# Sixteen conditioning tiles of the first output projection used in four batches inside its body, and the first heads' split done inside the last pair's iteration

**Profile.** One profiled execution on the slowest core, in us unless ns is written; L12 is line 12 of the kernel. 1 busy time (PEld: TensorE's weight loads), 2 busy tenths in 40 slices (PEclk: granted clock), 3 DMA queues, 4 the chain that ended last, 5 costly groups with the idle time before them and its releaser, 6 DMA issues.

```text
span 3182.1 us, 66481 instructions
## 1 busy us (share of the span) xinstructions
PE 3072.0 (97%) x26988; PEld 2866.9 (90%) x26988; DVE 1756.4 (55%) x2470; ACT 1304.4 (41%) x1701; POOL 304.3 (10%) x290
## 2 busy tenths in 40 slices
PE   6899999998999999999999899999999999999998
PEld 3688989887899999999999788987989999999998
DVE  2377777664644444444445666656474454444446
ACT  1355555542443333333333544444354343343433
POOL 0022221111300000000001311101130000000000
PEclk8899999999999999999999999999999999999999
DMA  9998777788687677676675765665445555555552
GB/s 340 317 307 258 256 247 253 252 274 275 214 275 251 196 243 232 213 252 212 227 257 179 245 222 151 213 225 192 139 134 166 166 166 166 166 166 166 166 166 77
DMA packets 541641, 685.67 MB, mean 215 GB/s; under 512 B 22225, under 2 KB 469257, under 8 KB 541065
## 3 DMA queue, kind: packets, MB, share of 16 engines
q1 hardware_dynamic: 484402, 625.43, 60.5%
q10 hardware_dynamic: 56960, 56.21, 5.3%
HBM read 650.88 MB, written 30.67 MB: 214 GB/s over the span
## 4 chain that ended last, share of the span: by engine, by line
PE 86%; DVE 5%; DMA 5%; ACT 2%; issue 2%; ACTq 0%; SPq 0%; DVEq 0%; POOL 0%; POOLq 0%
PE main L543 26%; PE main L545 25%; PE main L544 25%; PE bank L555 4%; DMA raw<-in_w_ada 2%; DMA gl_s<-in_state_gla 1%; PE bank L679 1%; DMA raw<-in_hg_w_out 1%; DVE w_lo L1817 1%; DMA raw<-in_hg_w_in 1%; ACT w_hi L1244 1%; DVE z L2298 0%; DVE z L2302 0%; DVE hg_s L2072 0%; PE bank L1122 0%
## 5 line engine op out<-in xcount | busy, mean ns | idle before, releaser
L1817 DVE TENSOR_TENSOR w_lo<-raw,w_hi 128x1024 fp32r<-128x1024 f32 x804 | 994.3, 1237 | 1213.8 <-ACT w_hi L1244 1210.1
L1244 ACT ACTIVATE w_hi<-raw 128x1024 fp32r<-128x1024 f32 x804 | 850.4, 1059 | 1562.4 <-PE main L545 1458.6
L543 PE MATMUL main<-a_hi,w_hi 128*128 128x288 f32 x4272 | 1297.5, 304 | 27.8 <-DVE a_lo L2332 16.3
L545 PE MATMUL main<-a_hi,w_lo 128*128 128x288 f32 x4272 | 1266.1, 296 | 0.0
L544 PE MATMUL main<-a_lo,w_hi 128*128 128x288 f32 x4272 | 1265.3, 296 | 0.0
L543 PEld LDWEIGHTS main<-a_hi,w_hi 128*128 128x128 f32 x4272 | 808.6, 189 | 70.2 <-issue 36.1
L544 PEld LDWEIGHTS main<-a_lo,w_hi 128*128 128x128 f32 x4272 | 808.4, 189 | 4.4 <-issue 1.7
L545 PEld LDWEIGHTS main<-a_hi,w_lo 128*128 128x128 f32 x4272 | 808.7, 189 | 0.0
L543 PE MATMUL main<-act_hi,w_hi 128*128 128x288 f32 x2048 | 606.3, 296 | 0.0
L545 PE MATMUL main<-act_hi,w_lo 128*128 128x288 f32 x2048 | 604.9, 295 | 0.0
L544 PE MATMUL main<-act_lo,w_hi 128*128 128x288 f32 x2048 | 601.9, 294 | 0.0
(11 more groups left out here) (317 smaller groups left out, 2017.6 us busy)
## 6 DMA issues: line engine op xcount, KB each, us to landing
raw<-in_w_ada SPq DMA_DIRECT2D x384, 512.0 KB, 6.5
raw<-in_w_up SPq DMA_DIRECT2D x256, 512.0 KB, 3.8
raw<-in_w_down SPq DMA_DIRECT2D x256, 512.0 KB, 3.4
raw<-in_hg_w_in SPq DMA_DIRECT2D x128, 512.0 KB, 6.5
raw<-in_gla_w_in SPq DMA_DIRECT2D x100, 512.0 KB, 3.8
raw<-in_hg_w_out SPq DMA_DIRECT2D x32, 512.0 KB, 4.8
gl_s<-in_state_gla ACTq DMA_DIRECT2D x32, 512.0 KB, 5.9
out_new_gla_sample<-gl_s ACTq DMA_DIRECT2D x32, 512.0 KB, 4.9
```

Of the source, the lines that this page charges most:

```text
L543: mm(out, hi, x_hi[:, kb, :], start=kb == 0, stop=False)
L545: last = mm(out, lo, x_hi[:, kb, :], start=False, stop=kb == KB - 1)
L1244: F(w_hi[:, st.split_slot(g)].rearrange("p k n -> p (k n)"), raw[:, slot, :], ACT.Copy).then_inc(hi_ready, 1)
L1817: V.tensor_tensor(w_lo[:, s].rearrange("p k n -> p (k n)"), raw[:, slot, :], w_hi[:, s].rearrange("p k n -> p (k n)").bitcast(F32), ALU.su ...
```

**Starting point.**

| what | value |
|---|---|
| time, median of 3 runs | 3181.95 us (3180.92 to 3183.24) |
| the profiled execution's own time | 3183.87 us |
| its span in the profile | 3182.1 us |
| mean granted TensorE clock | 0.983 |
| TensorE matmul (PE) busy | 3072.0 us, 97% |
| TensorE weight load (PEld) busy | 2866.9 us, 90% |
| VectorE (DVE) busy | 1756.4 us, 55% |
| ScalarE (ACT) busy | 1304.4 us, 41% |
| DMA, mean | 215 GB/s, 685.67 MB |
| chain that ended last | PE 86%, DVE 5%, DMA 5%, ACT 2%, issue 2% |

**Task.**

```python
cs = jax.nn.silu(c)
for l in range(DEPTH):
    mod = (cs @ w_ada[l] + b_ada[l])[:, None, :]
    sh1, sc1, g1, sh2, sc2, g2 = jnp.split(mod, 6, axis=-1)
    h = x * (1.0 + sc1) + sh1
    ...
        y, s = hgrn2_mixer(h, hg_w_in[j], hg_lb[j], hg_norm_w[j], hg_w_out[j], s_hg[j])
    ...
    x = layer_norm(ALPHA * x + (1.0 + g1) * y, ln_w[l, 0], ln_b[l, 0])
    h = x * (1.0 + sc2) + sh2
    y = jnp.square(jax.nn.relu(h @ w_up[l])) @ w_down[l]
    x = layer_norm(ALPHA * x + (1.0 + g2) * y, ln_w[l, 1], ln_b[l, 1])

def hgrn2_mixer(h, w_in, lb, norm_w, w_out, s0):
    ...
    o, s = gated_linear_recurrence(...)
    o = head_rms_norm(o, ...).reshape(B, T, HG_DIM) * jax.nn.silu(g)
    return o @ w_out, s
```

**Patch.** Of the 32 conditioning tiles of the stage, the first 16 stay in its head (4, 4, 6 and 2 tiles in steps 0 to 3) and the other 16 are used ahead of the products 11, 13, 15 and 17, four at a time. The two groups are summed in two banks (b5 and b6) where they were the two halves of b5, and each is copied, turned and added to `mod` by itself; so there is one more copy, turn and update, and later counts go up by one. The split of the first four feature blocks of `o` (`oh`, `ol`) is done in steps 13 and 14 of the last pair's iteration and no longer after its last step. In ScalarE's order of work, `hg_turned` and `hg_read_out` of the second head come before the cast of tile 5, and the second `hg_rstd` before the cast of tile 7; the copy of the conditioning sums comes before the cast of tile 8.

```diff
--- before.py
+++ after.py
@@ -173,14 +173,14 @@
 for step in range(3, 64):
     MLP_OPENING += [("a", i) for i in range(32) if step == max(6 * (i // 4), 3)] + first_weights(step + 3, min(step + 4, 64))
 HG = Stage(None, HG_PAIRS, 16, {3: 3, 4: 3, 5: 3, 6: 3, 7: 4}, "AVAV", lead=4 * KB, opening=HG_OPENING)
-HGO = Stage(HG, 1, 32, {0: 4, 1: 6, 2: 10, 3: 8, 4: 4}, emptied_by="V" * 8)
+HGO = Stage(HG, 1, 32, {0: 4, 1: 4, 2: 6, 3: 2, 11: 4, 13: 4, 15: 4, 17: 4}, emptied_by="V" * 8)
 MLP0 = Stage(HGO, 4, 64, {s: 4 for s in range(0, 48, 6)}, "A" * 8 + "V" * 8, lead=KB, opening=MLP_OPENING)
 LOW = Stage(MLP0, 1, 4, {0: 8, 1: 2, 2: 3, 3: 3}, emptied_by="A")
 GLA = Stage(LOW, GLA_HEADS, 24, emptied_by="AAAAVV")
 GLO = Stage(GLA, 1, 32, emptied_by="V" * 8)
 MLP1 = Stage(GLO, 4, 64, emptied_by="A" * 8 + "V" * 8)
 
-ADA_HG, ADA_HGO, ADA_LN0, ADA_MLP0, ADA_LOW = 5, 13, 14, 15, 19
+ADA_HG, ADA_HGO, ADA_HGO2, ADA_LN0, ADA_MLP0, ADA_LOW = 5, 13, 14, 15, 16, 20
 
 OUT_ORDER = PAIRED + [(p, t) for p in range(2, 8) for t in range(4)]
 OUT_DONE = [6, 7] + [4 * p + 3 for p in range(2, 8)]
@@ -876,7 +876,7 @@
             if first == 0:
                 pe.wait_ge(H["level_read"], 9 * HG_PAIRS - 1)
             for i in range(first, last):
-                ada(HGO, 0, i, i % KB, b5, 256 * (i // KB), i % KB == 0)
+                ada(HGO, 0, i, i % KB, (b5, b6)[i // KB], 0, i % KB == 0)
 
         def hgo_product(s, between=None, apart=False):
             p, t = OUT_ORDER[s]
@@ -890,26 +890,28 @@
             hgo_product(0, lambda: hg_level(pn, 7, False))
             hgo_fill(0, 4)
             hg_level(pn, 8, False)
-            hgo_product(1, lambda: [hgo_fill(4, 8), hg_turn(pn, 0), hg_sample_turn(pn)])
-            hgo_fill(8, 10)
+            hgo_product(1, lambda: [hgo_fill(4, 6), hg_turn(pn, 0), hg_sample_turn(pn)])
+            hgo_fill(6, 8)
             hg_turn(pn, 1)
             hg_read_out(pn)
-            hgo_product(2, lambda: [hgo_fill(10, 18), hg_out_head(pn, 0)])
-            hgo_fill(18, 20)
+            hgo_product(2, lambda: [hgo_fill(8, 11), hg_out_head(pn, 0)])
+            hgo_fill(11, 14)
             hg_sum(pn, 0)
             hg_prompt_state(pn)
-            hgo_product(3, lambda: [hgo_fill(20, 24), hg_out_head(pn, 1)])
-            hgo_fill(24, 28)
-            hg_sum(pn, 1)
-            hgo_product(4, lambda: hgo_fill(28, 32))
+            hgo_product(3, lambda: [hgo_fill(14, 16), hg_out_head(pn, 1)])
+            hgo_product(4, lambda: hg_sum(pn, 1))
             hgo_product(5)
             pe.wait_ge(H["o_read"], 2 * HG_PAIRS)
-            ada_turn(ADA_HGO, [b7[:, i * P:(i + 1) * P] for i in range(4)], hg["ada"])
+            ada_turn(ADA_HGO, [b7[:, i * P:(i + 1) * P] for i in range(2)], hg["ada"])
             hgo_product(6)
             for x in range(4):
                 hg_last_state(x)
                 hgo_product(7 + x)
             for s in range(11, 31):
+                if s in (11, 13, 15, 17):
+                    hgo_fill(2 * s - 6, 2 * s - 2)
+                if s == 20:
+                    ada_turn(ADA_HGO2, [b7[:, i * P:(i + 1) * P] for i in range(2)], hg["ada"])
                 hgo_product(s, (lambda: provisional_mean(0)) if s == 26 else None)
             hgo_product(31, apart=True)
 
@@ -956,6 +958,8 @@
             return lambda: pe.wait_ge(a_ready, a_at(e, 0))
 
         def ln0_ada(first, last):
+            if first == 0:
+                pe.wait_ge(mod_ready, ADA_HGO2)
             for i in range(first, last):
                 ada(MLP0, 0, i, i, b6, 0, i == 0, kind="lead")
 
@@ -1495,10 +1499,10 @@
             for s in range(16):
                 cast(HG, n, s + AHEAD)
                 hg_step(n, s, True, True)
+                if last_n and s == 13:
+                    act.wait_ge(H["o_ready"], 4)
+                    F(hg["oh"][:, :, :], o_buf[:, 0:4, :], ACT.Copy).then_inc(a_high, 1)
             level_exp(H, hg, n, 7)
-            if last_n:
-                act.wait_ge(H["o_ready"], 4)
-                F(hg["oh"][:, :, :], o_buf[:, 0:4, :], ACT.Copy).then_inc(a_high, 1)
             panel_done(HG, n, 15)
             act.wait_ge(H["o_ready"], 2 * n)
             silu_soft(H, hg["g"][:, :, :], panel(HG, 3))
@@ -1551,6 +1555,11 @@
                     split_o(3)
                 early_squares(2, s)
 
+        def hgo_ada_copy(bank, used, count):
+            act.wait_ge(ada_used, HGO.ada_tile(0, used))
+            act.wait_ge(ada_turned, count - 1)
+            F(hg["ada"][:, 0:256], bank[:, 0:256], ACT.Copy).then_inc(ada_copied, 1)
+
         def hg_out_projection():
             pn = HG_PAIRS - 1
             level_exp(H, hg, pn, 8)
@@ -1564,26 +1573,26 @@
             cast(HGO, 0, 4)
             hg_turned(pn, 0)
             hg_sample_turned(pn)
-            cast(HGO, 0, 5)
             hg_turned(pn, 1)
             hg_read_out(pn)
+            cast(HGO, 0, 5)
             hg_out(pn, 0)
             cast(HGO, 0, 6)
             hg_rstd(pn, 0)
             hg_out(pn, 1)
+            hg_rstd(pn, 1)
             cast(HGO, 0, 7)
-            hg_rstd(pn, 1)
             hg_prompt_state(pn)
             act.wait_ge(H["o_ready"], 2 * HG_PAIRS)
             split_o(3)
+            hgo_ada_copy(b5, KB, ADA_HGO)
             cast(HGO, 0, 8)
-            act.wait_ge(ada_used, HGO.ada_tile(0, 2 * KB))
-            act.wait_ge(ada_turned, ADA_HGO - 1)
-            F(hg["ada"][:, :], b5[:, :], ACT.Copy).then_inc(ada_copied, 1)
             for s in range(6, 32):
                 cast(HGO, 0, s + AHEAD)
                 if s in (9, 11):
                     hg_store(pn, (s - 9) // 2)
+                if s == 18:
+                    hgo_ada_copy(b6, 2 * KB, ADA_HGO2)
                 early_squares(0, s)
 
         def square(i, n, first, last):
@@ -2120,11 +2129,11 @@
             for s in range(16):
                 split(HG, n, s + AHEAD)
                 hg_step(n, s, True, True)
+                if last_n and s == 14:
+                    dve.wait_ge(a_high, a_at(1, 0))
+                    V.tensor_tensor(ol[:, :, :], o_buf[:, 0:4, :], hg["oh"][:, :, :].bitcast(F32), ALU.subtract
+                                    ).then_inc(a_ready, 1)
             level_mul(H, hg, n, 7)
-            if last_n:
-                dve.wait_ge(a_high, a_at(1, 0))
-                V.tensor_tensor(ol[:, :, :], o_buf[:, 0:4, :], hg["oh"][:, :, :].bitcast(F32), ALU.subtract
-                                ).then_inc(a_ready, 1)
             silu_lin(H, 2 * n + 2, hg["g"][:, :, :], panel(HG, 3))
 
         def hg_opening():
@@ -2278,9 +2287,11 @@
             low_part(1, 3, o_buf[:, 12:16, :])
             split(HGO, 0, 8)
             hg_masked(pn)
-            mod_update(1, 0, 2, ADA_HGO, [b7[:, 0:256], b7[:, 256:512]])
+            mod_update(1, 0, 1, ADA_HGO, [b7[:, 0:256]])
             for s in range(6, 32):
                 split(HGO, 0, s + AHEAD)
+                if s == 22:
+                    mod_update(1, 8, 1, ADA_HGO2, [b7[:, 0:256]])
                 if s and s - 1 in OUT_DONE:
                     p = OUT_DONE.index(s - 1)
                     dve.wait_ge(tile_done, HGO.tile(0, s - 1) + 1)
```

**Predicted.** The prediction took TensorE to bound the kernel overall and transfers the head of the first output projection. From 3182 us, 2 us for the split and 13 us recovered make 15 us, giving 3167 us, between 3161 and 3174.

**After the run.** New time over old: 0.9956, so close to no change.

The changed kernel takes 3169.78 us, the median of six runs (3168.33 to 3171.92), beside 3182.68 us for the kernel before in the same comparison. The ratio is 0.9956, with a 95% interval of 0.9945 to 0.9968: 12.9 us or 0.4% faster. The profiled execution took 3168.33 us, its span is 3166.5 us.

What follows compares the result with a forecast made beforehand.

Steps and rivals of the forecast that it cites:

- What bounds the stretch: Head of the first output projection: transfers set the time, with ScalarE waiting 39.4 us for weight tiles.
- Taking 21 us of transfer out: Head: 16 of 32 conditioning tiles leave, 16 x 1.30 = 21 us of transfer, more than TensorE idles.
- 13 us of recovery: Head: of the 16 us lost that remain after the split's 2 us, 13 us counted as recovered.
- The split inside the iteration, 2 us: Last pair's iteration: the earlier split removes TensorE's 2.9 us wait but adds its pass to VectorE; 2 us gained.
- What is left in hand-offs, 3 us: Head: 3 us stay lost in hand-offs between TensorE, ScalarE and VectorE, with fewer conditioning matmuls to cover them.
- its price for the clock: 690 to 760 us: TensorE's low clock, mean granted 0.90, estimated to cost 5 us of the 19 us lost.
- The body, 7.7 us: Body: four moved batches cost 7.7 us of matmuls, as much as leaves the head, net nothing; the ring hides transfers.
- The way to the other side: Hand-offs hold the head, only 2 us come, four body batches wait 2.6 us each: 3190 us; slower by over 0.2%: 0.03.

**Why the prediction was right, and where a step of it missed.**

The forecast was 3167 us in a range of 3161 to 3174, 15 us faster; measured are 3169.8 us, 12.9 us faster.

**What bounds the stretch: right in part.** The prediction said that in the head of the output projection (its first six products, with the conditioning tiles and the last heads' work between them) transfers set the time, since ScalarE waited 39.4 us for weight tiles. Tiles ahead of a weight tile did make it late: with six conditioning tiles fewer ahead of tile 5 its cast came 26.2 instead of 33.0 us behind the start of the head. But volume was only half of it. With all loads and all matmuls in place and only ScalarE's order changed, the kernel took 3175.4 us, 7.4 us less, so neither the volume alone nor TensorE's own work held the head. The kernel with 15.6 us of transfer less, most of it behind tile 5, and the old order gained only 5.1 us, and its queue stood at a share of 0.07 to 0.12 for 10 us. (A kernel that leaves out three quarters of the matmuls of 16 conditioning tiles took as long as before, but tells nothing here: four tiles took 1.91 us with 8 matmuls and 1.93 us with 32.)

The main cause of the measured gain is thus that TensorE no longer waits for small copies that stood in ScalarE's fixed order behind casts of late weight tiles. It was a loop: these tiles lay in the ring behind up to ten conditioning tiles, and the slots for them came free only as TensorE went on. The change opens it at two places, ScalarE's order and the tiles ahead. With the moved tiles alone the kernel took 3174.9 us (7.9 us less), and with both and the earlier split 12.9 us less. TensorE's idle time in the head fell from 13.4 to 2.8 us, and the slow clock that followed the waits, 5.0 us, went with it.

The Trainium skill bears on the fixed order, in "PSUM — Partial Sum Buffer", section "Engine vs sequencer instructions": the queues of ScalarE and VectorE are strict first in, first out. The trace agrees: in the kernel before, the copy that released TensorE at 726.75 us started at 726.33 us, behind a cast that had waited 12.26 us for its tile and one copy more, though its own input came from matmuls of 712.8 us; and with the old order put back into the changed kernel TensorE waits 3.65 us for the same copy again.

**Taking 21 us of transfer out "so transfers no longer bound the head": this step missed.** The prediction credited the moved tiles with 13 us of recovery and gave the new order of ScalarE no term at all. The moved tiles alone gave 7.9 us net, with the early split 10.1 us by the spans of the stage; the order brought the last 3.2 us. Transfers alone were the limit only once the order was right: with the new order and all tiles in their old place the queue's share was 0.99 to 1.05 over 40 us of the head. The sum came out near the measured one because the order was in the change as well, not because the step was right; that part was luck.

**The split inside the iteration, 2 us: right.** With the split alone put back to its old place the stage took 2.8 us longer and the kernel 3171.6 us, and the 2.94 us wait ahead of the first product returned. Against that stand 0.4 us by which the split lengthens the iteration.

**What is left in hand-offs, 3 us: right for the head, too low for the stage.** In the head it is 2.8 us of idling up to 727 us; the hand-offs at the start of the body, below, cost 2.2 us more. The recovered idle time is 10.6 us (13.4 - 2.8) and the recovered clock 5.0 us. The prediction had 13.9 us idle and 5 us for the clock as lost, over a slightly longer stretch, so its price for the clock was right.

**The body, 7.7 us: under-sized, and this is why the gain is 13 and not 15.** It cost 10.6 us, while 7.4 us of matmuls left the head. The prediction took this exchange as net nothing. The four batches and what lies around them cost 8.4 us (7.4 us of matmuls, 0.3 us for the second turn, some 0.7 us not traced), and the ring did hide their loads: over the four batches TensorE was busy 45.00 of 45 us at full clock. The other 2.2 us fall at the seam, the step from the head to the body. The chain that sets the first product of the body (product 6) is, in the changed kernel (start, us, what):

```profile
720.28 0.50 PE bank L785 x2
720.87 0.51 ACT rstd L1381
721.42 0.33 issue
721.75 1.05 ACT w_hi L1248
722.83 1.23 DVE w_lo L1826
724.05 0.38 DVE o_buf L2089
724.46 0.53 DVE o_buf L2090
725.01 1.17 ACT a_hi L1282
726.21 1.37 DVE a_lo L1831
727.62 0.40 PE main L543
```

The sum of squares of the last head (line 785) goes to ScalarE, then a cast and a split of tile 7 stand between it and the scaling of the last heads, because VectorE's order has the split of tile 7 ahead of that scaling. TensorE waits 1.04 and 0.62 us, and the first product of the body runs at a granted clock of 0.66 over 727 to 732 us; 5 x 0.34 = 1.7 us of clock are lost there. In the two kernels that have the tiles moved but ScalarE's old order, the body takes 97.3 us and not 99.7 us: there the waits lie in the head, which is 5.6 and 7.9 us longer than the changed kernel's. That the split of tile 7 is what makes the seam is read from this chain; it is not shown, as no kernel with VectorE's order changed was run.

**The way to the other side**, that the hand-off chain holds the head and each batch waits 2.6 us for its tiles (3190 us), had a true half: the hand-offs did hold the head, together with the transfers. The change repaired them, and the batches waited for nothing.

Together, by the exact ends of head and body: 16.5 us of idling and slow clock left the head; 2.2 us came back at the seam, 1.0 us around the batches and 0.4 us in the iteration, which leaves the 12.9 us.

**What to carry to other kernels.**

When an engine waits long for a transfer, look at what stands behind that wait in the same engine's order and who needs it: a short copy ahead of the late cast gave 7.4 us with no transfer saved. A load that goes through a ring has three causes of lateness (bytes, its place in the order of issue, and slots freed by the consumer), and shortening bytes that lay mostly behind the tile that was waited for gave 5.1 of 15.6 us. Two edits that open the same wait don't add: 7.4 and 7.9 us apart, with a third one of 2 to 3 us, were 12.9 us together, so each is to be priced with the other in place. An experiment that leaves work out must be seen in the trace to shorten that work: here a quarter of the matmuls took the same time as all of them.

**What the runs showed of the hardware that was not expected.**

- TensorE's clock fell to its lower level (0.50, 1.2 GHz) behind short waits too. In the kernel before the matmuls that start 0.9 us behind the 2.94 us wait run at 0.24 us each for 3.3 us, and at 0.13 us before and after. In the changed kernel waits of 1.04 and 0.62 us, one behind the other, were followed by a stretch at 0.66. A single wait of 1.71 us in the kernel before and one of 1.63 us in the changed kernel were followed by none. With ScalarE's new order alone a wait of 2.36 us was followed by none, and with three quarters of 16 tiles' matmuls left out a wait of 2.35 us was followed by a fall. The Trainium skill, "TensorE: Matmul & The Clock Gate", Part 1, says that the array's clock has two states, 1.2 and 2.4 GHz, and that how busy it has been of late chooses between them; the rows agree on both levels. They also show that waits of 1.6 to 1.7 us in sum can be followed by a fall, which cost 1.7 us, or by none.
- Matmuls on different groups of 32 columns of the array ran side by side: a group of four conditioning tiles took 1.93 us with 32 matmuls (four column blocks a tile) and 1.91 us with 8 (one block). Leaving blocks out saved nothing.
- The time of the untouched opening moves by several us from execution to execution: over the eight profiled ones the level matmuls ahead of the head start anywhere from 686.10 to 693.84 us, also between kernels that differ in nothing before them. Single runs of the kernel before lay between 3177.42 and 3191.72 us. A change of a few us is read from a stretch with its own start, not from whole spans.
